# Expert matmuls of a mixture-of-experts layer: 128 stationary columns in place of 96, and banks outside, terms inside

## The edit

The stationary operand of the experts' matmuls is 128 columns in place of 96. It is read from the same tile, where the columns of one row tile are followed by those of the next: columns 96 to 127 of an operand are the first 32 of the next row tile, and what they give lands in PSUM partitions 96 to 127, which nobody reads. The last row tile has no tile behind it and keeps 96 columns. So that it isn't the one that ends the sums, it comes second to last: `ROW_TILE` swaps the last two slots' weights in gate and up, and down takes its last two in reverse. For the bias, `sel` is followed directly by `sel_col` in one tile of 128. In both stages the loop over banks is now outside and that over the three terms inside; before, gate and up had it that way in the last slot alone (L844), and the other slots (L839) and down (L861) had the terms outside.

```diff
+ROW_TILE = (0, 1, 2, 3, 4, 5, 7, 6)
...
-        sel = at("sel", 18.25, [P, CAP], F32R)
-        sel_col = at("sel_col", 18.625, [P, NE])
+        sel_wide = at("sel_wide", 18.25, [P, P], F32R)
+        sel, sel_col = sel_wide[:, 0:CAP], sel_wide[:, CAP:P]
...
+        def stationary(a, kt):
+            wide = P if kt < CT - 1 else CAP
+            return a[:].rearrange("p k c -> p (k c)")[:, kt * CAP:kt * CAP + wide], wide
...
-                    src = gu_w[bass.ds(e, 1), s].rearrange("o p n -> (o p) n")
+                    src = gu_w[bass.ds(e, 1), ROW_TILE[s]].rearrange("o p n -> (o p) n")
...
-                    nc.tensor.matmul(bank[b][0:CAP, :], sel[:], b_gu[:, b * NCOL:(b + 1) * NCOL],
+                    nc.tensor.matmul(bank[b][:], sel_wide[:], b_gu[:, b * NCOL:(b + 1) * NCOL],
                                      start=True, stop=False)
                 for s in range(GU_SLOTS):
                     pe.wait_ge(gu_lo, GU_SLOTS * n + s + 1)
                     terms = ((xT_hi, hi[s % 4]), (xT_hi, lo[s]), (xT_lo, hi[s % 4]))
-                    if s < GU_SLOTS - 1:
-                        for a, w in terms:
-                            for b in range(4):
-                                mm = nc.tensor.matmul(bank[b][0:CAP, :], a[:, s, :], w[:, b * NCOL:(b + 1) * NCOL],
-                                                      start=False, stop=False)
-                    else:
-                        for b in range(4):
-                            for i, (a, w) in enumerate(terms):
-                                mm = nc.tensor.matmul(bank[b][0:CAP, :], a[:, s, :], w[:, b * NCOL:(b + 1) * NCOL],
-                                                      start=False, stop=(i == 2))
-                            if b == 1:
-                                mm.then_inc(gate_done, 1)
+                    for b in range(4):
+                        for i, (a, w) in enumerate(terms):
+                            cols, wide = stationary(a, ROW_TILE[s])
+                            mm = nc.tensor.matmul(bank[b][0:wide, :], cols, w[:, b * NCOL:(b + 1) * NCOL],
+                                                  start=False, stop=(s == GU_SLOTS - 1 and i == 2))
+                        if s == GU_SLOTS - 1 and b == 1:
+                            mm.then_inc(gate_done, 1)
                     mm.then_inc(gu_used, 1)
...
                 for r in range(4):
                     pe.wait_ge(dn_lo, 4 * n + r + 1)
-                    for kk in range(2):
+                    for kk in (0, 1) if r < 3 else (1, 0):
                         kt = 2 * r + kk
-                        for i, (a, w) in enumerate(((actT_hi, hi[r]), (actT_hi, lo[GU_SLOTS + r]), (actT_lo, hi[r]))):
-                            for n2 in range(2):
-                                mm = nc.tensor.matmul(bank[4 + n2][0:CAP, :], a[:, kt, :],
+                        for n2 in range(2):
+                            for i, (a, w) in enumerate(((actT_hi, hi[r]), (actT_hi, lo[GU_SLOTS + r]),
+                                                        (actT_lo, hi[r]))):
+                                cols, wide = stationary(a, kt)
+                                mm = nc.tensor.matmul(bank[4 + n2][0:wide, :], cols,
                                                       w[:, kk * D + n2 * NCOL:kk * D + (n2 + 1) * NCOL],
-                                                      start=(kt == 0 and i == 0), stop=(kt == CT - 1 and i == 2))
+                                                      start=(kt == 0 and i == 0), stop=(kt == CT - 2 and i == 2))
                     mm.then_inc(dn_used, 1)
```

More of the change, by code:

```diff
@@ L1330, in _ @@
             pool.wait_ge(sel_col_ready, 1)
-            nc.gpsimd.tensor_copy(sel[:], sel_col[:, 0:1].to_broadcast([P, CAP])).then_inc(sel_ready, 1)
+            nc.gpsimd.tensor_copy(sel, sel_col[:, 0:1].bitcast(F32).to_broadcast([P, CAP])).then_inc(sel_ready, 1)
             for i in range(2):
@@ L1351, in select @@
             def select(e):
-                nc.gpsimd.tensor_copy(sel[:], sel_col[:, bass.ds(e, 1)].to_broadcast([P, CAP])).then_inc(sel_ready, 1)
+                nc.gpsimd.tensor_copy(sel, sel_col.bitcast(F32)[:, bass.ds(e, 1)].to_broadcast([P, CAP])).then_inc(sel_ready, 1)
             def scatter(n, e):
@@ L1704, in _ @@
             take_counts(3)
-            V.tensor_tensor(sel_col[:], ident[:, 0:NE], ident[:, NE:2 * NE], ALU.add).then_inc(sel_col_ready, 1)
+            V.tensor_tensor(sel_col, ident[:, 0:NE], ident[:, NE:2 * NE], ALU.add).then_inc(sel_col_ready, 1)
             dve.wait_ge(count_done, 1)
```

## The program it belongs to

```python
gu = xe @ w_gu[e] + b_gu[e]              # (rows, 1024) @ (1024, 2048)
gate, up = gu[:, :D_FF], gu[:, D_FF:]
gate = jnp.minimum(gate, SWIGLU_LIMIT)
up = jnp.clip(up, -SWIGLU_LIMIT, SWIGLU_LIMIT)
act = (up + 1.0) * gate * jax.nn.sigmoid(SWIGLU_ALPHA * gate)
y = act @ w_down[e] + b_down[e]          # (rows, 1024) @ (1024, 1024)
```

## The kernel as it stood

| what | value |
|---|---|
| median time | 1760.48 us |
| the profiled execution: its own time, its span | 1761.58 us, 1759.8 us |
| TensorE matmul (PE) | 1719.5 us busy, 98% of the span, 7871 matmuls |
| TensorE weight load (PEld) | 1274.9 us busy, 72% |
| VectorE, ScalarE, GpSimd busy | 1530.6 us, 1060.8 us, 181.3 us |
| chain that ended last | PE 95%, DVE 2%, DMA 1%, ACT 1% |
| of it gate and up (L839, L844), down (L861) | 35% + 5%, 20% |
| mean weight load, 128 x 96 (L839) and 128 x 128 (L555) | 161 ns, 188 to 189 ns |
| granted TensorE clock, mean | 0.989 |
| DMA share and rate, 1630 to 1640 us (no weights due) | 0.08, 23 GB/s |
| weight slot (1 MB), from issue to landing | 7.0 us (w_gu), 7.8 us (w_down) |

### One profiled run, no edit

How to read it: one execution, slowest core, us unless ns; L and a number is a source line. 1 busy time by engine, 2 the same in 40 slices (tenths; PEclk the granted TensorE clock), 3 DMA queues, 4 the chain that set the end, 5 groups by cost and what they waited for, 6 DMA issues and landing times.

```text
span 1759.8 us, 22599 instructions
## 1 busy us (share of the span) xinstructions
PE 1719.5 (98%) x7871; PEld 1274.9 (72%) x7871; DVE 1530.6 (87%) x1274; ACT 1060.8 (60%) x814; POOL 181.3 (10%) x180
## 2 busy tenths in 40 slices
PE   7999989999999999999999999999999999999977
PEld 6888878878886777777777777777777777777646
DVE  4999988957577999999999999999999999999875
ACT  5222222245266777777777777777777777777544
POOL 1000000000001111211121112111211111111100
PEclk9999999999999999999999999999999999999979
DMA  5333322223387999999999999999999999999461
GB/s 179 96 96 96 96 84 61 77 67 97 132 326 298 362 371 367 373 368 375 364 368 373 371 363 377 371 368 363 372 375 366 359 375 368 365 371 372 181 244 48
DMA packets 110614, 485.39 MB, mean 276 GB/s; under 512 B 11443, under 2 KB 20619, under 8 KB 77232
## 3 DMA queue, kind: packets, MB, share of 16 engines
q1 hardware_dynamic: 102240, 464.88, 71.0%
q0 software_dynamic: 8208, 19.99, 3.6%
q10 hardware_dynamic: 128, 0.03, 0.0%
HBM read 476.71 MB, written 16.78 MB: 280 GB/s over the span
## 4 chain that ended last, share of the span: by engine, by line
PE 95%; DVE 2%; DMA 1%; ACT 1%; issue 0%; ACTq 0%; DVEq 0%; SPq 0%
PE banks L839 35%; PE banks L555 22%; PE banks L861 20%; PE banks L844 5%; PE banks L943 2%; PE banks L831 2%; PE banks L762 1%; PE banks L822 1%; PE banks L813 1%; DVE cv L1450 1%; PE banks L918 1%; PE banks L773 1%; PE banks L679 0%; DMA b_raw<-in_b_gu 0%; PE banks L638 0%
## 5 line engine op out<-in xcount | busy, mean ns | idle before, releaser
L1757 DVE TENSOR_TENSOR lo<-wslot,hi 128x2048 fp32r<-128x2048 f32 x253 | 567.7, 2282 | 28.1 <-ACT hi L1155 28.1
L1155 ACT CAST hi<-wslot 128x2048 fp32r<-128x2048 f32 x252 | 482.1, 1913 | 163.6 <-PE banks L839 111.7
L1762 DVE TENSOR_TENSOR lo<-wslot,hi 128x2048 fp32r<-128x2048 f32 x128 | 292.9, 2289 | 47.1 <-ACT hi L1164 47.1
L1164 ACT CAST hi<-wslot 128x2048 fp32r<-128x2048 f32 x128 | 244.8, 1915 | 110.4 <-PE banks L839 79.6
L839 PE MATMUL banks<-hi,xT_lo 128*96 128x512 f32 x896 | 243.1, 393 | 0.0
L839 PE MATMUL banks<-hi,xT_hi 128*96 128x512 f32 x896 | 243.0, 393 | 0.0
L839 PE MATMUL banks<-lo,xT_hi 128*96 128x512 f32 x896 | 242.9, 392 | 0.0
L989 ACT CAST whi<-raw 128x1024 fp32r<-128x1024 f32 x80 | 83.9, 1053 | 260.4 <-DMA raw<-in_w_in 200.0
L839 PEld LDWEIGHTS banks<-lo,xT_hi 128*96 128x96 f32 x896 | 144.6, 161 | 62.2
L839 PEld LDWEIGHTS banks<-hi,xT_lo 128*96 128x96 f32 x896 | 144.6, 161 | 62.1
L839 PEld LDWEIGHTS banks<-hi,xT_hi 128*96 128x96 f32 x896 | 144.3, 161 | 62.4 <-DVE lo L1757 0.4
(11 more groups left out here) (266 smaller groups left out, 2368.3 us busy)
## 6 DMA issues: line engine op xcount, KB each, us to landing
wslot<-in_w_gu SPq DMA_DIRECT2D x256, 1024.0 KB, 7.0
wslot<-in_w_down SPq DMA_DIRECT2D x128, 1024.0 KB, 7.8
raw<-in_w_in SPq DMA_DIRECT2D x40, 512.0 KB, 3.7
raw<-in_w_in SPq DMA_DIRECT2D x32, 256.0 KB, 3.1
yb<-y_rows SPq DMA_DIRECT2D x4, 2048.0 KB, 10.4
raw<-in_w_ret_out SPq DMA_DIRECT2D x8, 512.0 KB, 3.8
raw<-in_w_conv_out SPq DMA_DIRECT2D x8, 512.0 KB, 3.7
raw<-in_w_o SPq DMA_DIRECT2D x8, 512.0 KB, 3.8
```

The costliest lines, as they stand in the source:

```text
L1155: nc.scalar.copy(hi[s % 4][:], wslot[s][:]).then_inc(gu_hi, 1)
L1164: nc.scalar.copy(hi[r][:], wslot[GU_SLOTS + r][:]).then_inc(dn_hi, 1)
L1757: V.tensor_tensor(lo[s][:], wslot[s][:], hi[s % 4][:].bitcast(F32), ALU.subtract).then_inc(gu_lo, 1)
L1762: V.tensor_tensor(lo[GU_SLOTS + r][:], wslot[GU_SLOTS + r][:], hi[r][:].bitcast(F32), ALU.subtract).then_inc(dn_lo, 1)
```

## Forecast, written ahead of the run

TensorE was taken to bound the experts, busy for all of 100 us. Widening takes 17.5 us off its path, to about 1743; 1.5 us kept back gives 1744.5 us, between 1740.5 and 1751.

## Timing with the edit

New time over old: 1.0017, so close to no change.

The kernel became a little slower: 1764.26 us against 1761.73 us, a ratio of 1.0017 (95% interval 1.001 to 1.0024), some 2.5 us more, where 16 us less were forecast (1744.5 us against 1760.48). The profiled execution has a span of 1762.6 us.

What follows compares the result with a forecast made beforehand.

Steps and rivals of the forecast that it cites:

- 4.2 ns a matmul: Experts' matmuls: distance between starts falls from 0.2309 us with 96 columns to the input projection's 0.2267 us with 128.
- 130 x 32 x 4.2 ns = 17.5 us: Gate and up, down and bias: 130 widened matmuls an expert, 32 experts, take 17.5 us off TensorE's path.
- The loops: Gate, up and down: order of banks and terms gives nothing by itself, 0.2309 us a matmul either way.
- The two things that might have kept part of the gain: Experts: a short wait for down's fourth low part and the DMA share; 1.5 us taken for both.
- the small lead: Down's fourth low part: lead of 0.35 us shrinks by 0.2 us; wait at most 0.2 us an expert, 6 us in all.
- the DMA engines at a share of 0.98: Experts: DMA already at 372 GB/s; the shorter expert asks for some 378, so part of the gain may be kept.
- The other side: Experts' matmuls: longer weight load or clock dip; 3 ns more on each would end at about 1773 us; slower 0.03.
- a longer load that no longer hides under a matmul: Experts: wider weight load shows while converters and DMA share the memory; one of two mechanisms for slower, 0.03.
- a lower clock: Experts: granted clock dips with the fuller array; the other mechanism for slower, chance 0.03.

## Review

### Why the prediction was wrong

**The main cause: the start of the wide operand.** In the experts' tiles the row tiles lie 96 columns, 384 bytes, apart, so every second one starts 128 bytes past a multiple of 256 from the tile's start. A wide stationary operand there kept the matmuls of gate and up 233.0 ns apart on average, against 230.9 ns for gate and up before; those at a multiple of 256 settled at 227, but behind an odd tile only after 3 or 7 slower matmuls (means 228.1 and 229.8). Gains and losses cancelled: gate and up have a mean of 230.87 ns before and 230.95 after. Two kernels that moved the operands, and so read some columns of the neighbouring row tile, show what the start is worth; they are probes and don't compute the layer. With all eight operands at a multiple of 256 bytes and 128 columns, the matmuls took 226.7 ns, but for the first 5 to 10 behind the transposes, and the kernel 1747.98 us, against 1761.92 for the kernel before in the same comparison; with all operands 128 bytes past such a multiple (seven of them 128 wide, the last 96) it took 1768.94 us.

**The step that failed: 4.2 ns a matmul, carried over from the projection.** The prediction took the distance of the projection's 128-column matmuls (0.2267 us) for that of the experts' wide ones, and saw in 128 against 96 columns the only difference. But the projection's stationary operands are 512 bytes apart, in tiles that lie whole kilobytes from the experts' tiles, so all of them start well; the comparison held width and start at once. With every start good the difference is 230.0 ns narrow against 226.7 ns wide, 3.3 of the 4.2 ns. 130 x 32 x 4.2 ns = 17.5 us was credited; none of it came. The diff had the clue, the index `kt * CAP` with CAP = 96, and the profile before had another: its narrow matmuls, too, took 230.4 ns on average in even slots of gate and up and 231.2 ns in odd ones (231.6 in the last).

**A term that was left out: the first matmuls behind the transposes.** An expert has two such places, the bias and the start of down. Timelines of TensorE, first the kernel before, then after:

```profile
1020.43 1.15 PE L831 MATMUL banks<-b_gu,sel 128*96 128x512 f32 x4
1021.41 1.08 PE L839 MATMUL banks<-hi,xT_hi 128*96 128x512 f32 x4
```

```profile
1021.37 1.18 PE L836 MATMUL banks<-b_gu,sel_wide 128*128 128x512 f32 x4
1022.39 0.39 PE L844 MATMUL banks<-hi,xT_hi 128*128 128x512 f32 x1
```

The four bias matmuls take 1.02 us in place of 0.98, and the first distance in down 314 ns in place of 291. A wide load takes 188 ns and a narrow one 161. The growth goes with the width and hardly with the start: the first distance in down took 291 ns before and 292 with 96 columns at good starts, but 314 ns after, 314 with 128 columns at good starts and 317 with the operands 128 bytes past them. That the longer load doesn't lie wholly under the short transposes is the likely reason, and was not tested by itself. The Trainium skill's page "TensorE: Matmul & The Clock Gate", section "LDWEIGHTS (loading the stationary operand)", has the load go with the columns, P / 1.2 ns; for 32 columns more that is an estimate of 26.7 ns, and the trace agrees with the step (27 ns), though not with the level (188 ns against an estimate of 107). The two places add 37 + 23 ns an expert, 1.9 us in all. The rest of down adds 21 ns and gate and up 7 ns an expert. Together that is 88 ns, the measured growth of the expert from 35.50 to 35.59 us; 32 times it is 2.8 us, the difference of the two profiled spans, beside 2.5 us between the medians.

**The loops were rightly given nothing.** With the order alone changed the kernel took 1762.05 us against 1761.92; with the loops of before and the wide operands 1764.56 us, much as with both (1764.26).

**The two things that might have kept part of the gain kept none.** They were the small lead with which VectorE writes the low part of down's fourth weight slot before TensorE uses it, and the DMA engines at a share of 0.98. With all wide operands well placed the DMA moved 377 GB/s, VectorE was busy 95.5 us in 100, and TensorE waited for neither between 560 and 1640 us.

**The other side was named with the wrong mechanism.** The fear was a longer load that no longer hides under a matmul while the memory is busy, or a lower clock. The granted clock stayed at 1.00 in the experts, and an odd tile took 0.2325 us with a DMA share of 0.00, as against 0.2330 on average under full traffic. The recorded load is hardly longer at a bad start either: on average 188.5 ns for odd row tiles and 187.7 for even ones in gate and up. Only behind the transposes, in the two places above, does the longer load seem to show.

**What stays open.** For wide operands the runs show that the start decides, not by what mechanism, and only two starts, 128 bytes apart, were tried. For 96 columns the start alone doesn't explain what is seen. In the kernel with all operands 128 bytes past, the one narrow row tile had 226.7 ns in one expert and 231.3 in the next, in turn, with the same instructions and addresses; its mean of 229.3 ns is that of two rhythms. In the kernel after, the same tile at the same start, behind the same badly placed neighbour, took 231.3 ns over the same eleven distances in every expert. So the stream of loads and matmuls seems to fall into one of several rhythms, and what came earlier has a say in which; why it does, and whether a change of start from one tile to the next has a cost of its own, was not separated. A layout with the row tiles 128 columns apart, which would keep each tile's own columns, wasn't tried, so its total isn't known.

### What to carry to other kernels

When a price is read from another part of the same kernel, compare the addresses of the operands too, not only shape and type: stride and start of each operand belong to the form of an instruction. Here the widening lost 2.5 us with operands 384 bytes apart, and a probe with every operand at a multiple of 256 bytes from the tile's start gained 13.9 us. Count such a multiple from the tile that was measured, not from address zero: only two starts were compared, and the tiles' own start was the same in all kernels. And where TensorE is the whole chain, average the distances of its matmuls by their place in the loop: here a pattern that repeated to half a nanosecond from expert to expert pointed to the program's own operands, not to traffic. Look at single experts as well as at the mean, as a mean of 229.3 ns was one of 226.7 and 231.3.

### What the runs showed of the hardware

- Matmuls of 128 stationary and 512 moving float32r columns followed each other at 226.7 ns where the stationary operand started at a multiple of 256 bytes from the tile's start, at 232.1 to 232.7 ns on average where all started 128 bytes past one, and at 233.0 ns where bad starts alternated with good ones (gate and up). The Trainium skill's page "SBUF — State Buffer", section "Operand start alignment", asks of a start that it be a multiple of the element size, as a matter of what is allowed; all starts here are, and among them the speed differed by 2.8%.
- A slow start has an effect behind it: after an odd tile the next, well placed one took 3 or 7 matmuls in gate and up, and 1 to 4 in down, until the distance settled at 227 ns. With no bad start between them, row tiles 1 to 7 of gate and up held 227 ns throughout, up to the last distance, which leads to the transposes.
- With 96 columns, all well placed, the distances repeated 229 231 232 228 ns (mean 230.0) and never fell to 227: with good starts throughout, the kernel with fewer columns had the slower matmuls, although the load itself was 27 ns shorter.
- The same 96-column matmuls, at the same addresses 128 bytes past a multiple of 256, ran at 226.7 ns in 15 experts and at 231.3 ns in 16, in turn. Neither 96 columns nor such a start rules 227 ns out; the distance also depends on what ran before.
